# The mixing's piece moved to the front of each slot of TensorE's program

## The diff under test

The call of the mixing's piece goes from behind the folded query weights to the front of the slot. The work of a slot is the same.

```diff
                     at = (T - 1) * SLOTS + n
                     I, o = divmod(T * SLOTS + n, TOPK)
                     v = 4 * (I - STREAM) + o // SET - V_LAG
+                    for M, m in mixed_at(at):
+                        mixing(M, m)
                     if o % SET == 0 and 0 <= v < SETS and v // SET not in BY_TOKEN:
                         sum_set(v)
                     for R in routed_at(at, TURN_AT):
@@
                             project(UNIT_SLOTS[at - part], part, UNIT_PARTS)
                     if at in FOLD_SLOTS:
                         fold(FOLD_SLOTS[at], FOLD_SLOTS[at] + 1)
-                    for M, m in mixed_at(at):
-                        mixing(M, m)
                     if at == GAINS_AT:
                         gain_rows()
```

## What the kernel has to compute

```python
def peer_ffn(n, w_query, sub_keys, expert_u, expert_v):
    ...
        q = (xt @ w_query).reshape(T, Hh, 2, PEER_HALF)
        s = jnp.einsum('thpc,pnc->thpn', q, sub_keys).astype(jnp.float32)
        sv, si = lax.top_k(s, K)
        ...
        fv, fi = lax.top_k(cand, K)
        eidx = jnp.take_along_axis(cidx, fi, axis=-1)
        g = jax.nn.softmax(fv, axis=-1)
        ue = expert_u[eidx]
        ve = expert_v[eidx]
        act = jax.nn.gelu(jnp.einsum('td,thkd->thk', xt, ue).astype(jnp.float32), approximate=False)
        return jnp.einsum('thk,thkd->td', (g * act).astype(xt.dtype), ve)
```

```python
    # stick-breaking attention, one block of 128 queries
    z = jnp.einsum('bhtd,bhsd->bhts', qb, kh)
    lneg = jnp.where(mask, jax.nn.log_sigmoid(-z), 0.0)
    rexcl = lax.cumsum(lneg, axis=3, reverse=True) - lneg
    A = jnp.where(mask, jnp.exp(jax.nn.log_sigmoid(z) + rexcl), 0.0)
    return jnp.einsum('bhts,bhsd->bhtd', A, vh)
```

## The kernel as it stood

| | |
|---|---|
| median of three runs | 3102.94 us (3092.48 to 3103.88) |
| the profiled execution's own time, and its span | 3102.96 us, 3101.4 us |
| busy: TensorE, VectorE, ScalarE, GpSimd | 85%, 69%, 26%, 52% |
| DMA moved | 1071.75 MB, mean 346 GB/s |
| chain of work that ended last | PE 55%, DVE 17%, DMA 12%, issue 5%, POOL 5%, ACT 4% |

### Its profile

The page is one execution under the profiler, slowest core; times in us unless marked ns, Lnnn a source line. Parts: engine busy times, 40 slices in busy tenths (PEclk is TensorE's granted clock), DMA queues, the critical chain, the costliest instruction groups (busy, mean ns, idle before and its releaser), DMA issues.

```text
span 3101.4 us, 36389 instructions
## 1 busy us (share of the span) xinstructions
PE 2620.7 (85%) x12372; PEld 1662.7 (54%) x12372; DVE 2137.8 (69%) x5237; ACT 802.4 (26%) x1766; POOL 1621.3 (52%) x1567
## 2 busy tenths in 40 slices
PE   8999998866877767778687787667999999999998
PEld 6898744323444344444354443445666666666664
DVE  5451646457989879887988887774677755565556
ACT  2231213212323223232243243783111101000001
POOL 0000356577666666655656567665445554455544
PEclk9999999977887878988798798778999999999999
DMA  7103689799999999998989999999999999999998
GB/s 260 49 29 140 229 317 345 282 409 364 382 408 370 397 379 381 385 360 322 403 336 386 353 376 388 393 361 403 371 372 378 383 402 402 403 401 401 402 399 303
DMA packets 338896, 1071.75 MB, mean 346 GB/s; under 512 B 33876, under 2 KB 74136, under 8 KB 337688
## 3 DMA queue, kind: packets, MB, share of 16 engines
q0 software_dynamic: 221184, 805.40, 67.3%
q1 hardware_dynamic: 117528, 264.01, 22.8%
HBM read 1029.03 MB, written 40.26 MB: 345 GB/s over the span
## 4 chain that ended last, share of the span: by engine, by line
PE 55%; DVE 17%; DMA 12%; issue 5%; POOL 5%; ACT 4%; SPq 1%; DVEq 0%; ACTq 0%; POOLq 0%
PE bank L2209 20%; PE xs L2209 15%; PE xs_ahead L2209 14%; DVE work L2021 6%; PE acc L2209 6%; DMA weights<-u_blocks 4%; DMA work<-expert_u,chosen 4%; POOL work L1276 3%; POOL work L1256 3%; DMA work<-expert_v,idx_v 2%; DVE work L1673 2%; DVE work L1681 2%; ACT work L1296 1%; DVE rest L1905 1%; DMA out<-y 1%
## 5 line engine op out<-in xcount | busy, mean ns | idle before, releaser
L1256 POOL DMA_INDIRECT work<-expert_u,chosen x716 | 771.9, 1078 | 837.1 <-DVE dots L2021 351.8
L1276 POOL DMA_INDIRECT work<-expert_v,idx_v x516 | 518.6, 1005 | 399.8 <-PE acc L2209 260.3
L2021 DVE CUSTOM_DVE_ANT_0 work<-work,xs 128x1024 f32<-128x1024 f32 x418 | 506.4, 1216 | 62.4 <-DMA work<-expert_u,chosen 51.4
L2209 PE MATMUL xs_ahead<-work 64*128 64x128 f32 (+3 forms) x1746 | 426.1, 402 | 91.1 <-ACT weights L1296 41.2
L2209 PE MATMUL bank<-weights 128*128 128x256 f32 x2016 | 465.8, 385 | 22.8 <-DMA weights<-u_blocks 22.8
L2021 DVE CUSTOM_DVE_ANT_0 work<-work 128x1024 f32<-128x1024 f32 x298 | 364.1, 1223 | 162.2 <-DMA work<-expert_u,chosen 159.1
L2209 PEld LDWEIGHTS bank<-weights 128*128 128x128 f32 x2016 | 388.6, 193 | 130.6 <-issue 54.4
L2209 PE MATMUL acc<-work,lw 128*32 128x512 f32 x2064 | 338.7, 716 | 91.7 <-DMA work<-expert_v,idx_v 89.4
L2209 PEld LDWEIGHTS xs_ahead<-work 128*128 128x128 f32 (+1 forms) x1746 | 261.9, 214 | 245.2 <-issue 199.4
L1673 DVE TENSOR_TENSOR work<-work,weights 128x256 f32<-128x256 f32 x128 | 54.5, 426 | 371.3 <-ACT work L1544 294.7
L2209 PE MATMUL bank<-weights,n2T 128*128 128x256 f32 x1024 | 265.5, 418 | 23.6 <-ACT lw L1296 22.1
(11 more groups left out here) (281 smaller groups left out, 3516.2 us busy)
## 6 DMA issues: line engine op xcount, KB each, us to landing
work<-expert_v SPq DMA_DIRECT2D x128, 512.0 KB, 13.7
weights<-u_blocks SPq DMA_DIRECT2D x126, 512.0 KB, 14.6
work<-kv_dram SPq DMA_DIRECT2D x72, 256.0 KB, 6.2
weights<-w_dram SPq DMA_DIRECT2D x32, 512.0 KB, 20.2
w_dram<-weights SPq DMA_DIRECT2D x7, 2048.0 KB, 11.0
weights<-w_in SPq DMA_DIRECT2D x6, 2048.0 KB, 19.3
work<-expert_u,chosen POOLq DMA_INDIRECT x716, 8.6
mix_dram<-work SPq DMA_DIRECT2D x34, 256.0 KB, 3.3
```

Source lines behind the costliest of these rows:

```text
L1256: pool.indirect_dma_start(out=slot(s), out_offset=None, in_=expert_u, in_offset=bass.IndirectOffsetOnAxis(ap=chosen[:, G % PICKED_HEADS, k ...
L1276: pool.indirect_dma_start(out=slot(s), out_offset=None, in_=expert_v, in_offset=bass.IndirectOffsetOnAxis(ap=picks, axis=0)).then_inc(v_la ...
L2021: nc.vector.tensor_tensor_reduce(slot(s), slot(s), rows, 1.0, 0.0, ALU.mult, ALU.add, dots[:, d:d + 1]).then_inc(dotted, 1)
L2209: return nc.tensor.matmul(out_, lhsT, rhs, start=start, stop=stop, skip_group_check=True)
```

## Forecast, written ahead of the run

The prediction took the gathers, and how early their buffers come free, as the bound. Later U rows cost about 20 us, with a small gain from earlier mixing results counted within that: 3120 us, range 3080 to 3165 us.

## On the chip

Slower: a run takes 0.7% more time than it did.

| | median | lowest to highest | runs |
|---|---|---|---|
| before | 3099.6 us | 3092.48 to 3103.88 | 4 |
| with the change | 3124.76 us | 3123.0 to 3126.62 | 4 |

The ratio is 1.007, with a 95% interval of 1.004 to 1.0099: the change makes the kernel slower, by 25 us between the medians, by 12 to 31 us if the interval is applied to 3099.6 us. The kernel before had medians of 3099.6, 3101.3 and 3105.12 us in the three sets of runs of this document, so differences of a few microseconds between sets are not read.

A forecast was written before the change was run, and what follows sets the result against it.

The forecast's parts named there:

- the sign: Whole kernel: chance 0.40 for slower by over 0.5%, 0.34 for within 0.5%, 0.26 for faster by over 0.5%.
- the V buffers come free late and that this reaches VectorE as late U rows: 450 to 2150 us: V sets summed behind the mixing piece delay GpSimd's gathers; VectorE gets U rows later, about 20 us.
- 160 to 240 us of longer waits for V sets: GpSimd, 450 to 2150 us: its waits for V sets, 242.5 us in 80 times, grow by this much.
- a tenth counts because queued transfers hide the rest: DMA share 0.94 to 1.00 hides most of GpSimd's longer waits; a tenth reaches VectorE as later U rows, about 20 us.
- two to three microseconds more each time: Added wait per V set, from the mixing piece ahead: 3.60 us for eight matmuls, plus its waits for VectorE.
- all of the cost comes by the V set: The only cost priced was V buffers freed late behind the mixing piece, reaching VectorE as about 20 us.
- the mixing's earlier results bring little: VectorE waited only 49.0 us for TensorE's mixing results, partly slack before U rows: a small gain within the 20 us.
- The way to the other side: Mixing fills TensorE's 96.8 us, VectorE's 49.0 us go nearly whole, gathers spread better: about 3060 us; faster had chance 0.26.

## Looking back

### Why the prediction was right on the time and on the sign, and where it was wrong

Main cause, outright: TensorE runs its program in order, and the mixing's piece waits for VectorE. Set first, it holds behind it the work of the slot that used to fill that wait, the sum of a V set above all. The V buffers come free late, GpSimd, which issues in order, issues the U rows behind them late, and VectorE waits for them: 131.1 us before and 144.2 us after in the early stage (from 370 us to 694.2 and 706.1 us, where tile 2 is mixed), 75.0 and 93.0 us in the late stage (from there to 2168.2 and 2189.9 us, tiles 3 to 8). Of these 31.1 us VectorE got 9.5 back in shorter waits for the mixing's logarithm on ScalarE; the two stages together grew by 21.7 us. The waits at their source are in TensorE: in the late stage it waited 95.7 us for VectorE in the mixing before (66.0 and 29.7) and 127.6 us after (80.9 and 46.7).

That the V set's place sets the waits for U rows is shown by eight kernels. In the late stage they are 75.0 to 81.4 us in the four that keep the V set ahead of the piece there (the kernel before, two with other work behind the piece, and one changed for tile 2 alone), and 90.8 to 93.0 us in the four that put it behind. What this costs in all is less sure. With the V set last in the slot the loss is 8.9 us (ratio 1.002, 1.0004 to 1.0037). With the piece first in the slots of a V set alone, where it overtakes little else, it is 24.4 us (ratio 1.0078, 1.005 to 1.0106), as much as the change (25 us, ratio 1.007, 1.004 to 1.0099). And there is a second cost, which needs no late V set: with the scores and projections alone behind the piece the kernel lost 13.6 us (ratio 1.0042, 1.0027 to 1.0056), with the turned lists and weights behind it as well 30 us (ratio 1.0096, 1.0065 to 1.0126). How much of the 25 us is due to each was not separated, as the costs don't add up.

- The time. Forecast were 3120 us (3080 to 3165 us); measured were 3124.76 us. The sign is right. That the number is so near is in part luck, as the next points say.
- That the V buffers come free late and that this reaches VectorE as late U rows: right, and shown. VectorE's waits for U rows rose by 30.0 us from 450 to 2150 us (177.2 to 207.2 us), where about 20 us in all were forecast.
- That 160 to 240 us of longer waits for V sets would come, of which a tenth counts because queued transfers hide the rest: wrong in both factors. GpSimd's waits for V sets rose by 52.2 us (242.5 to 294.7), and more than half as much reached VectorE. The step that failed is the product of "two to three microseconds more each time" with 80 waits, times a tenth. The first factor was too large as more than half of the V sets have no piece in their slot (by the program's tables of steps 64 of 119; the frequent pieces z and s fall on 30). Besides, the longer V wait often only took the place of a wait for a U buffer: in the late stage the first rose from 197.6 to 240.1 us and the second fell from 78.8 to 34.0 us. The two errors, one too high and one too low, cancelled.
- That all of the cost comes by the V set: not so. The prediction priced nothing for the turned lists, weights, scores and projections. With the V set alone put back ahead of the piece the kernel took 3131.11 us, no less than with the change.
- That the mixing's earlier results bring little: right in size, wrong in place. VectorE's waits for TensorE in the mixing didn't shrink (49.0 and 49.5 us); those for ScalarE's logarithm did, from 46.9 to 37.4 us. The prediction had no term for them.
- The way to the other side, that mixing fills the waits for V rows: these went from 96.8 to 92.9 us only.

What stays open: how the scores and the turned lists come to cost their part. With the V set ahead and all else behind the piece, VectorE's added waits of the late stage are for the logarithm (8.5 us), U rows (4.4 us), scores (3.8 us) and one step at the end of a tile's mixing (3.2 us), and the stage is 18.1 us longer. TensorE shows it as longer matmuls and not as waits: its idle time of the stage is 373.9 us against 374.0 us, its busy time 18.2 us more. Whether the slower matmuls are the cause or follow from the delays was not told apart. Nor was it shown why the costs don't add up.

### What to carry to other kernels

Here all seven orders that put the waiting piece ahead of other work, in all slots or in some, lost time against the one that had it last. In an in-order engine that interleaves several chains, first try to put the piece that waits for another engine last in its slot and the work whose inputs are long there first: what stands ahead fills the wait, what stands behind inherits it. Before moving a piece look at the rows of its waits, and price everything that it will overtake, not only the item with the best-known consumer. A wait of an issuing engine that grows may only replace another of its waits; count the waits of the engine that paces the kernel.

### What the runs showed of the hardware

The granted clock differs a little between orders of the same work. The median over the runs of its mean over the kernel was 0.906 before and, in the same set of runs, 0.8985 with the V set ahead of the piece and all else behind it; it was 0.902 with the change. With only scores and projections behind the piece it was 0.904 against 0.905, no clear difference. The two levels show in one kind of piece of the changed kernel (timeline of TensorE): behind the wait of 3.03 us it took 2.08 us, and 10.5 us later, with no wait ahead of it, 1.02 us. The granted clock was 0.50 from 564 to 566 us (1.2 GHz) and 1.00 from 574.6 to 576.2 us (2.4 GHz); from 561 to 564 us TensorE had been busy for 0.03 us.

```profile
564.06 2.08 PE L2209 MATMUL xs_ahead<-work,neg_tri 128*128 128x512 f32 x2 [3.03 <-DVE work L1681]
...
574.60 1.02 PE L2209 MATMUL xs_ahead<-work,neg_tri 128*128 128x512 f32 x2
```

By the Trainium skill, "TensorE: Matmul & The Clock Gate", section "HAM oscillation — how this bites in real kernels", a wait for data lets the clock fall, so that the next work starts cold; this trace agrees (granted clock 0.50 and 2.08 us behind the wait, 1.00 and 1.02 us without). The Trainium skill, "Trainium Kernel Development and Optimization", section "Performance Expectations", warns that matmul busy time is a poor measure of how near a kernel is to its limit. Nor does it measure work here: with the V set ahead of the piece and all else behind it, TensorE's busy time rose by 18.2 us in the stretch in which tiles 3 to 8 are mixed, with the same matmuls.
